# A two-layer hybrid mixer network: ScalarE and VectorE serve the weight stream one chunk behind, after each step's small operations

## What was changed

In the third part of the mixer and in the fourth, ScalarE and VectorE do the small operations of a step first; the tick, and the evacuation, bias or gate that goes with a finished block, are those of the chunk before. In the attention (the loop over `HA` heads) ScalarE does the two exponentials' maps of a head ahead of the copy of the last head's turned weights, and VectorE's ticks and evacuations come one chunk later. Nothing is computed in another way, and TensorE's own list is the same.

```diff
             for h in range(HA):                       # act, attention
+                diff.act_exp(act, h)
                 if h:
                     diff.act_wT(act, h - 1)
-                diff.act_exp(act, h)
                 for n in range(3 * h, 3 * h + 3):
                     b, c = second[n]
+                    if n == 3 * h + 1 and h:
+                        diff.act_out(act, h - 1)
+                    elif n == 3 * h + 2 and h + 1 < HA:
+                        diff.act_qT(act, h + 1)
                     tick_act(act, b.chunks[c])
                     if c == 3:
                         b.evacuate_act(act)
-                    if n == 3 * h and h:
-                        diff.act_out(act, h - 1)
-                    elif n == 3 * h + 1 and h + 1 < HA:
-                        diff.act_qT(act, h + 1)
...
             for h in range(2 * len(third)):           # act, third part
-                b, c = third[h // 2]
-                if h % 2:
-                    tick_act(act, b.chunks[c])
+                b, c = third[h // 2 - 1]
+                if h % 2 and h > 1:
                     gates_of_last(b, c)
...
+                if h % 2 and h > 1:
+                    tick_act(act, b.chunks[c])
 
             fourth = self.grid(self.fourth)
+            before = third[-1:] + fourth
             for h in range(2 * len(fourth)):
-                b, c = fourth[h // 2]
+                b, c = before[h // 2]
                 if h % 2:
-                    tick_act(act, b.chunks[c])
                     gates_of_last(b, c)
...
+                if h % 2:
+                    tick_act(act, b.chunks[c])
+
+            b, c = fourth[-1]
+            tick_act(act, b.chunks[c])
...
             for h in range(HA):                       # dve, attention
                 diff.dve_mask(dve, h)
-                for n in range(3 * h, 3 * h + 3):
+                for n in range(3 * h - 1, 3 * h + 2):
                     b, c = second[n]
                     if n == 3 * h:
                         diff.dve_mix(dve, h)
-                    tick_dve(dve, b.chunks[c])
-                    if c == 3:
-                        b.evacuate_dve(dve)
-                    if n == 3 * h + 1 and h + 1 < HA:
+                    elif n == 3 * h + 1 and h + 1 < HA:
                         diff.dve_kT(dve, h + 1)
+                    if n >= 0:
+                        tick_dve(dve, b.chunks[c])
+                        if c == 3:
+                            b.evacuate_dve(dve)
+            b, c = second[-1]
+            tick_dve(dve, b.chunks[c])
+            b.evacuate_dve(dve)
 
             for h in range(2 * len(third)):           # dve, third part
-                b, c = third[h // 2]
-                if h % 2:
-                    tick_dve(dve, b.chunks[c])
+                b, c = third[h // 2 - 1]
+                if h % 2 and h > 1:
                     if c + 1 == len(b.chunks):
                         if b in self.A.branch:
                             self.A.dve(dve, self.A.branch.index(b))
...
+                if h % 2 and h > 1:
+                    tick_dve(dve, b.chunks[c])
+
+            self.A.dve(dve, 1)
             fourth = self.grid(self.fourth)
+            before = third[-1:] + fourth
             for h in range(2 * len(fourth)):
-                b, c = fourth[h // 2]
+                b, c = before[h // 2]
                 if h % 2:
-                    tick_dve(dve, b.chunks[c])
                     if c == 3 and b in self.C.branch:
                         self.C.dve(dve, self.C.branch.index(b))
...
+                if h % 2:
+                    tick_dve(dve, b.chunks[c])
+
+            self.B.dve_bias(dve, 1)
+            b, c = fourth[-1]
+            tick_dve(dve, b.chunks[c])
```

## The program it belongs to

```python
def _hybrid_mixer(h, layer, w_in, gate_bias, ...):          # h: 256 x 1024
    qa, ka, va, zb, xbc, dtb, qc, kc, vc, gpre = jnp.split(h @ w_in, SPLIT_POINTS, axis=-1)
    o_a = _diff_attention(qa, ka, va, ...)    # 8 heads, w = softmax(map 0) - lam * softmax(map 1)
    o_b = _mamba2(zb, xbc, dtb, ...)          # convolution, silu, chunked scan, 16 heads
    o_c = _stick_breaking(qc, kc, vc)         # 16 heads
    proj = einsum('bsrc,rcd->bsrd', stack([o_a, o_b, o_c]), w_branch)
    gates = sigmoid(gpre + gate_bias)
    return sum_r(gates * proj) @ w_out

def block(args):                              # of _stick_breaking, for each head
    z = einsum('bqhd,bkhd->bhqk', qblk, k) * scale
    log_stay = where(strict, log_sigmoid(-z), 0.0)
    after = cumsum(log_stay, reverse=True) - log_stay
    a = where(strict, exp(log_sigmoid(z) + after), 0.0)
    return einsum('bhqk,bkhd->bqhd', a, v)
```

## Baseline

| what | value |
|---|---|
| time, median of 3 runs | 2500.4 us (2498.25 to 2504.82) |
| the profiled execution's own time, and its span | 2500.21 us, 2498.1 us |
| TensorE, VectorE, ScalarE busy | 91%, 66%, 46% of the span |
| mean granted clock of TensorE | 0.941 |
| a rounding (ScalarE, line 250), mean | 1047 ns, 737 of them |
| a split (VectorE, line 254), mean | 1401 ns, 737 of them |
| first mixer, about 220 to 700 us; second, about 1145 to 1618 us | TensorE busy 450.31 of 480 us and 440.24 of 473 us |

### Its profile

One profiled execution on the slowest core, in us unless ns is written; L12 is line 12 of the kernel. 1 busy time (PEld: TensorE's weight loads), 2 busy tenths in 40 slices (PEclk: granted clock), 3 DMA queues, 4 the chain that ended last, 5 costly groups with the idle time before them and its releaser, 6 DMA issues.

```text
span 2498.1 us, 33499 instructions
## 1 busy us (share of the span) xinstructions
PE 2279.3 (91%) x12480; PEld 1925.2 (77%) x12480; DVE 1660.5 (66%) x2142; ACT 1152.8 (46%) x1658; POOL 356.2 (14%) x143
## 2 busy tenths in 40 slices
PE   7998998889989989989988899899978947999999
PEld 6886888768868878878877678688777836887887
DVE  6765665478767756766664578667666554667997
ACT  4443454364444434434553554444444123546785
POOL 3431000000015413411000000054201010000000
PEclk9998998889989989999998999999989857999999
DMA  8765543234657747756442345577632000658996
GB/s 298 240 211 148 169 134 108 88 121 132 192 173 238 223 140 246 234 161 181 143 137 76 93 140 164 168 220 234 204 103 71 3 1 6 231 188 262 361 360 231
DMA packets 320169, 426.86 MB, mean 171 GB/s; under 512 B 28192, under 2 KB 220080, under 8 KB 320032
## 3 DMA queue, kind: packets, MB, share of 16 engines
q1 hardware_dynamic: 315904, 412.45, 51.8%
q0 software_dynamic: 4016, 12.56, 1.8%
q10 hardware_dynamic: 112, 0.04, 0.0%
HBM read 423.90 MB, written 1.05 MB: 170 GB/s over the span
## 4 chain that ended last, share of the span: by engine, by line
PE 77%; DVE 7%; ACT 6%; issue 5%; DVEq 2%; DMA 1%; PEld 1%; POOL 1%; POOLq 0%; ACTq 0%; PEldq 0%; SPq 0%
PE ps L267 18%; PE ps L269 18%; PE ps L268 18%; PE ps L514 10%; PE ps L3171 4%; ACT hi L250 3%; DVE lo L254 2%; PE ps L300 2%; PE ps L1056 1%; ACT room L932 1%; DVE room L1141 1%; PE ps L505 1%; DMA raw<-in_w_up 1%; DVEq L1098 1%; DVEq L733 1%
## 5 line engine op out<-in xcount | busy, mean ns | idle before, releaser
L254 DVE TENSOR_TENSOR lo<-raw,hi 128x1024 fp32r<-128x1024 f32 x737 | 1020.8, 1401 | 605.7 <-ACT hi L250 599.5
L250 ACT CAST hi<-raw 128x1024 fp32r<-128x1024 f32 x737 | 768.2, 1047 | 864.1 <-PE ps L269 690.9
L267 PE MATMUL ps<-hi,xT_hi 128*128 128x512 f32 (+2 forms) x1440 | 574.7, 399 | 5.6 <-issue 4.9
L269 PE MATMUL ps<-hi,xT_lo 128*128 128x512 f32 (+2 forms) x1440 | 563.1, 391 | 0.0
L268 PE MATMUL ps<-lo,xT_hi 128*128 128x512 f32 (+2 forms) x1440 | 562.1, 390 | 0.0
L267 PEld LDWEIGHTS ps<-hi,xT_hi 128*128 128x128 f32 x1440 | 279.4, 194 | 58.7 <-issue 6.5
L269 PEld LDWEIGHTS ps<-hi,xT_lo 128*128 128x128 f32 x1440 | 278.2, 193 | 56.8
L268 PEld LDWEIGHTS ps<-lo,xT_hi 128*128 128x128 f32 x1440 | 279.3, 194 | 51.4
L684 POOL TENSOR_SCALAR room<-room,vecs 128x1536 f32<-128x1536 f32 x28 | 131.4, 4692 | 232.6 <-DMA room<-in_w_ada 232.6
L267 PE MATMUL ps<-xT_hi,hi 128*128 128x256 f32 x544 | 160.5, 295 | 0.0
L268 PE MATMUL ps<-xT_lo,hi 128*128 128x256 f32 x544 | 155.0, 285 | 0.0
(11 more groups left out here) (531 smaller groups left out, 3214.4 us busy)
## 6 DMA issues: line engine op xcount, KB each, us to landing
raw<-in_w_mix_in SPq DMA_DIRECT2D x368, 256.0 KB, 2.9
raw<-in_ffn_w_in SPq DMA_DIRECT2D x352, 256.0 KB, 3.4
raw<-in_ffn_w_out SPq DMA_DIRECT2D x176, 256.0 KB, 2.9
raw<-in_w_gate SPq DMA_DIRECT2D x128, 256.0 KB, 4.5
raw<-in_w_up SPq DMA_DIRECT2D x128, 256.0 KB, 6.2
raw<-in_w_down SPq DMA_DIRECT2D x128, 256.0 KB, 5.1
room<-in_w_ada SPq DMA_DIRECT2D x32, 768.0 KB, 6.1
raw<-in_w_branch SPq DMA_DIRECT2D x96, 256.0 KB, 3.0
```

Of the source, the lines that this page charges most:

```text
L250: nc.scalar.copy(hi[c.hi_slot][:, 0:c.cols], raw[c.slot][:, 0:c.cols]).then_inc(rounded, 1)
L254: nc.vector.tensor_tensor(lo[c.slot][:, 0:c.cols], raw[c.slot][:, 0:c.cols], hi[c.hi_slot][:, 0:c.cols], ALU.subtract).then_inc(split, 1)
L267: pe.matmul(out, a[0], b[0], start=start, stop=False)
L269: return pe.matmul(out, a[1], b[0], start=False, stop=stop)
```

## Forecast, written ahead of the run

TensorE bounds the mixers, busy 450.31 of 480 us in the first. Idle time of 13.5 us a mixer, 27 for two, plus 6 of clock make 33 us: 2500.4 - 33 = 2467 us, 8 times in 10 between 2448 and 2488.

## Timing with the edit

The kernel now needs 2.2% less time.

| | before | after |
|---|---|---|
| time, median of 4 runs | 2499.32 us (2497.17 to 2504.82) | 2446.2 us (2443.78 to 2447.37) |
| ratio | | 0.9779, 95% interval 0.9762 to 0.9795 |
| the profiled execution's own time, and its span | 2500.21 us, 2498.1 us | 2445.78 us, 2443.8 us |
| TensorE, VectorE, ScalarE busy | 91%, 66%, 46% | 93%, 68%, 47% |
| mean granted clock of TensorE | 0.941 | 0.944 |

What follows compares the result with a forecast made beforehand.

Steps and rivals of the forecast that it cites:

- 12 of the 15.7 us of waits go: Stick-breaking heads: 12 of TensorE's 15.7 us of waits at sums (line 1056) and outputs (line 1070) would go.
- the attention counts zero: Attention: the 4.6 us wait at line 887 hangs on an output copy whose place is unchanged, so zero gain.
- The rival of the prediction: Attention: TensorE waits at outputs, about 1.5 us by 14 heads; whole kernel 2515 us; slower by over 0.3%: 0.05.
- The clock term: Stretch of the longest waits, granted clock 0.83: shorter idle stretches may win back some 3 us a mixer, 6 in all.
- 1.5 us at line 1224: Line 1224, where VectorE's line 1309 stands behind a split: 1.5 of the 3.4 us of wait would go.
- worst case: Fourth part's start: a later evacuation holds branch C's turning, stick-breaking waits only move; with the attention's waits, 2515 us.

## Afterwards

### Why the prediction had the direction right and the size too small

The forecast was 2467 us, between 2448 and 2488; measured were 2446.2 us, 53.1 less than before where 33 were forecast. Two steps of the sum failed: the attention was put at nothing and won 6.7 us a mixer, and a higher clock was put at 3 us a mixer where TensorE's busy time fell by 10.5, about 6.4 of it by the clock.

**The main cause of the gain.** Of the 26.5 us that the first mixer lost, 18.5 lie in the stick-breaking stretch (from the attention's last product to the last output of stick-breaking). There TensorE waited for a small operation of VectorE or ScalarE; VectorE had a split ahead of it, the split wanted a rounding, and ScalarE's rounding waited for the matmuls of the chunk then running. It is a loop through three strictly ordered lists, and it needs two things at once: a rounding tied to the running chunk, and a small operation of the same step behind it. Taking away either one breaks it. Four kernels show this, all with the attention changed: with neither remedy the stretch took 137.8 us, with roundings and splits a chunk later (the lag) alone 115.9, with the small operations first (the order) alone 119.7, with both 119.1; the whole kernel took 2487.9, 2439.74, 2447.86 and 2446.2 us. The kernel before has a subtraction whose sums ended at 407.90 us and which started at 411.94; with the lag, with the order and with both it starts 0.04 us after its sums. Stretches with the same list took 115.4 to 119.4 us, so no difference between the three remedies is shown in this stretch. Why the whole kernel with the lag alone took 6.5 us less than the change is not settled.

The Trainium skill, page "TensorE: Matmul & The Clock Gate", section "Architectural detail: the array is 16× 32×32, not 1× 128×128", says that the queues of ScalarE and VectorE are strictly first in, first out. The trace agrees: VectorE sat idle for 6.74 us in front of a split, though the subtraction behind it had its sums 2.90 us before the split began.

**The step "12 of the 15.7 us of waits go" was too high, and came near by luck.** The waits that it named, of the stick-breaking sums and outputs (lines 1056 and 1070), fell from 15.7 to 7.3 us, by 8.4. All seven waits at the outputs went, and the three of 0.9 us at the sums. The longest, at the sums of the first pair of heads, fell only from 4.3 to 3.3 us: before the change the rounding ahead of it had not waited for TensorE. The one at the last pair grew from 1.9 to 4.0 us, since the rounding there now stands behind eight of the convolution's operations on ScalarE instead of four, and the split waits 5.44 us for it; with the lag alone it again stands behind four, and the wait was 2.2 us. TensorE's idle time in the stretch still fell by 11.1 us (18.34 to 7.28), because a wait of 2.6 us that the prediction had not counted went too: the turning of branch A, which waited for VectorE behind the same late split.

**The step "the attention counts zero" failed.** It read that the copy of a head's output keeps its place among ScalarE's operations, and concluded that TensorE's wait for it stays. The place was the same, the time was not: the four exponentials stood between the turned weights and that copy, and now start before the weights are turned (in the head shown, 0.65 us before), so the copy comes 2.14 us after the turning instead of 3.12. The attention took 95.5 us instead of 102.2, and the wait of 4.6 us vanished. That is 6.7 us a mixer, 13.4 for two; the attention's change alone took the kernel from 2500.28 to 2487.9 us.

**The rival of the prediction was real, but the other half of the change cleared it.** The prediction feared that exponentials ahead of the copy of the turned weights make TensorE wait at each head's outputs. With VectorE's ticks put back to the chunk at hand, that wait stood there: 6.9 us in six heads, and the attention took 105.2 us, longer than before. VectorE's lag lets the mask start when the scores end (0.05 us after them in the head shown; before, a split of 1.23 us stood in between and it was 1.40), so the exponentials are nearly done when the weights come: their copy starts 0.64 us after the turning, where without the lag it was 1.98. With the lag but without ScalarE's order the attention took 100.7 us. One half alone wins 1.5 us, the other loses 3.0; together they win 6.7. The feared price of 1.5 us a head was near the 6.9 us in six heads; but 14 such waits make 21 us, more than the 14.6 that lead from 2500.4 to the rival's 2515.

**The clock term was mis-sized.** The prediction gave 3 us a mixer for a higher granted clock. TensorE's busy time for the same instructions fell by 10.5 us a mixer: 7.4 in the stick-breaking stretch, 0.9 in the attention, 2.2 in the last stretch. By the clock column, the time lost to the lower level is estimated as length times one less the clock. It was 16.5 + 3.4 + 2.0 = 21.8 us in the last three stretches before (0.88, 0.94, 0.98) and 11.9 + 3.5 + 0 = 15.4 us after (0.90, 0.94, 1.00): about 6.4 of the 10.5 us. What makes up the other 4 us is not settled; the ends of matmuls are modelled in the profile, so part of a short gap may count as busy. The clock also differs between equal lists: with the same waits the stick-breaking stretch took 115.4 us at 0.94 and 119.1 at 0.90.

The Trainium skill, in the section "Part 1: The HAM clock gate (the "warmup" mystery)" of the same page, gives TensorE two clock levels, full and half. The trace agrees in a run of equal matmuls in the last section, which came every 0.11 us at the full level and every 0.21 us where the clock column reads 0.50.

**The step "1.5 us at line 1224" (the transposes of the scan's inputs) was near its wait and missed what followed.** That wait for VectorE (3.4 us) fell to 1.2 us. But the turning of branch C then waited 5.0 us instead of 1.0, since the evacuation that frees its banks now stands behind the first scan weights and a split, and TensorE's clock in the 44.3 us up to the scan's first output was 0.92. With the lag alone the split stands ahead of the weights, and this wait was 1.9 us. The prediction named this late evacuation only as part of its worst case. With that evacuation put ahead of the weights alone, the wait was 1.3 us, the clock 1.00, and the kernel took 2429.78 us instead of 2446.2. So the change gives back about 6.4 us a mixer there, of which 3.7 are the wait.

The sum by mixer: forecast 13.5 us of idle time and 3 of clock, measured 16.0 of idle time and 10.5 of busy time.

### What to carry to other kernels

When an engine that feeds a stream also serves a chain of small operations, look for a stream step that waits on the work now running and stands ahead of a small operation: cut the tie or change the order; here one of the two was enough. An operation whose place in a list is unchanged can still move in time; read what stands between its input and it. After a reordering, check the operations that free buffers, since one that slips behind a long one can cost more than its wait: here 3.7 us of wait and 2.7 us of busy time at a lower clock.

### What the runs showed of the hardware that was not expected

The clock also fell where TensorE was never idle. After the change, in two windows of 4 us inside the stick-breaking stretch (columns as above):

```profile
428.00:432.00 4.00, 4.00 (x37) 4.00 (x36) 2.37 (x3) 3.83 (x6) 0.00 (x0) 0.96 0.59 193
432.00:436.00 4.00, 4.00 (x20) 4.00 (x20) 1.95 (x3) 0.00 (x0) 0.00 (x0) 0.50 0.00 0
```

From 429.86 to 438.26 us TensorE issued the matmuls of the scan's step sizes, 16 columns wide, one after another without a wait. The first came every 0.11 us; while they ran the clock fell from its full level to half (1.2 of 2.4 GHz), and the rest came every 0.21 us. From 432 to 452 us the mean clock was 0.75 though TensorE was busy for 20.00 of the 20 us, so the clock that this part loses is not owed to a wait in it.
